# Norm, transposes and router logits by tile inside the output projection

**Trace summary.** The page is one execution under the profiler, slowest core; times in us unless marked ns, Lnnn a source line. Parts: engine busy times, 40 slices in busy tenths (PEclk is TensorE's granted clock), DMA queues, the critical chain, the costliest instruction groups (busy, mean ns, idle before and its releaser), DMA issues.

```text
span 1816.0 us, 17088 instructions
## 1 busy us (share of the span) xinstructions
PE 1568.0 (86%) x6653; PEld 876.6 (48%) x6653; DVE 488.8 (27%) x1446; ACT 305.6 (17%) x695; POOL 110.5 (6%) x176
## 2 busy tenths in 40 slices
PE   3999799999799999978999997789999746877771
PEld 3555455445455544455555445545554443444440
DVE  3207890204500031442010443641010320111013
ACT  3016001203210001143000113530100201101100
POOL 5000000001100000000000101000000010000003
PEclk9898799999999999999999999999999857998996
DMA  9960022110431425133123311001242327999995
GB/s 257 213 195 8 24 58 58 46 47 1 123 120 48 139 93 185 47 134 145 47 69 115 106 62 47 1 0 53 63 148 110 139 81 283 423 421 423 422 421 200
DMA packets 131252, 253.06 MB, mean 139 GB/s; under 512 B 9840, under 2 KB 87664, under 8 KB 116848
## 3 DMA queue, kind: packets, MB, share of 16 engines
q1 hardware_dynamic: 114352, 183.03, 28.3%
q0 software_dynamic: 16832, 69.12, 11.8%
HBM read 214.21 MB, written 37.91 MB: 139 GB/s over the span
## 4 chain that ended last, share of the span: by engine, by line
PE 72%; DMA 12%; DVE 8%; issue 3%; ACT 3%; POOL 1%; SPq 1%; DVEq 0%; ACTq 0%; POOLq 0%
PE ps L612 20%; PE ps L553 9%; PE ps L565 9%; PE ps L575 9%; DMA arena<-slot_rows 9%; PE ps L554 2%; PE ps L566 2%; PE ps L576 2%; PE ps L1072 2%; PE ps L1051 1%; PE ps L963 1%; PE ps L638 1%; DVE work_all L1505 1%; PE ps L862 1%; PE ps L1017 1%
## 5 line engine op out<-in xcount | busy, mean ns | idle before, releaser
L612 PE MATMUL ps<-bulk 128*128 128x512 f32 x848 | 372.4, 596 | 4.5 <-issue 4.5
L612 PEld LDWEIGHTS ps<-bulk 128*128 128x128 f32 x848 | 159.8, 191 | 196.4 <-issue 196.4
L565 PE MATMUL ps<-bulk 128*128 128x512 f32 x384 | 198.5, 599 | 4.5 <-DMA bulk<-in_w_in 4.5
L553 PE MATMUL ps<-bulk 128*128 128x512 f32 x384 | 198.6, 599 | 0.8 <-DVE work_all L1525 0.8
L575 PE MATMUL ps<-arena,bulk 128*128 128x512 f32 x384 | 196.7, 594 | 1.8 <-DVE arena L1563 1.8
L1051 PE MATMUL ps<-bulk,arena 128*64 128x256 f32 x1024 | 116.5, 386 | 8.9 <-DMA bulk<-in_w_exp_gate 8.1
L566 PEld LDWEIGHTS ps<-bulk 128*128 128x128 f32 x384 | 73.5, 192 | 92.9 <-issue 92.9
L554 PEld LDWEIGHTS ps<-bulk 128*128 128x128 f32 x384 | 73.5, 192 | 92.9 <-issue 92.9
L576 PEld LDWEIGHTS ps<-arena,bulk 128*128 128x128 f32 x384 | 73.0, 190 | 91.8 <-issue 91.8
L1051 PEld LDWEIGHTS ps<-bulk,arena 128*64 128x64 f32 x1024 | 82.5, 139 | 48.6 <-issue 22.1
L1072 PE MATMUL ps<-bulk,arena 128*64 128x512 f32 x256 | 71.6, 710 | 11.1 <-ACT arena L1418 11.1
(11 more groups left out here) (338 smaller groups left out, 1588.0 us busy)
## 6 DMA issues: line engine op xcount, KB each, us to landing
bulk<-in_w_exp_gate SPq DMA_DIRECT2D x32, 1024.0 KB, 22.5
bulk<-in_w_exp_up SPq DMA_DIRECT2D x32, 1024.0 KB, 24.6
bulk<-in_w_exp_down SPq DMA_DIRECT2D x32, 1024.0 KB, 23.4
bulk<-in_w_in SPq DMA_DIRECT2D x48, 512.0 KB, 5.1
bulk<-in_w_in SPq DMA_DIRECT2D x7, 2048.0 KB, 10.5
slot_rows<-arena POOLq DMA_DIRECT2D x1, 13056.0 KB, 69.4
bulk<-in_w_mem_kv SPq DMA_DIRECT2D x4, 2048.0 KB, 9.6
arena<-slot_rows SPq DMA_DIRECT2D x16, 512.0 KB, 26.0
```

Of the source, the lines that this page charges most:

```text
L553: mm(ps[b][:, 0:TP], tw[s][:, k, :], hT[:, k, 0:TP], start=k == 0, stop=k == KD - 1)
L565: mm(ps[4 * q + 1][:, 0:TP], tw[2 * q][:, k, :], hT[:, k, 0:TP], start=k == 0, stop=k == KD - 1)
L612: last = mm(ps[4 + n % 2][:, :], lhs[:, k, tok:tok + P], ring[f % 2][:, k, :], start=k == 0, stop=k == KD - 1)
```

**Timings so far.**

| what | value |
|---|---|
| median of 3 runs | 1818.38 us (1818.23 to 1819.93) |
| the profiled execution, own time | 1817.59 us |
| its span | 1816.0 us, mean granted clock 0.932 |
| TensorE matmul (PE) busy | 1568.0 us, 86% |
| VectorE (DVE) busy | 488.8 us, 27% |
| ScalarE (ACT) busy | 305.6 us, 17% |
| GpSimd (POOL) busy | 110.5 us, 6% |
| DMA | 253.06 MB, mean 139 GB/s |
| chain that ended last | PE 72%, DMA 12%, DVE 8%, issue 3%, ACT 3% |

**Task.**

```python
def layer_forward(...):
    ...
    x1 = x + merged @ w_out                     # 640 x 1024, w_out 1024 x 1024
    y = x1 + hmoe(x1, ffn_norm_g, ...)

def hmoe(x, ...):                               # 32 experts: 4 groups of 8; D_EXPERT 256
    h = rmsnorm(x, ffn_norm_g)
    g_logit = hb @ w_group_router + b_group_router          # 4 columns
    g_idx = argmax(g_logit);  g_w = softmax(g_logit)[g_idx]
    e_logit = (hb @ w_expert_router + b_expert_router)[g_idx]   # 8 of 32 columns
    top_p, top_i = lax.top_k(softmax(e_logit), 2); top_p = top_p / sum(top_p)
    hid = silu(hb @ w_exp_gate) * (hb @ w_exp_up)           # of the two experts of each token
    return (hid * combine) @ w_exp_down
```

**Change tried.** Second-half items are followed by the work of their tile. VectorE forms the norm and `h2` of tile t right behind the second add of that tile; ScalarE squares each tile by itself. TensorE transposes tile t-1 behind item t, and computes the logits of tile t-2 in the middle of item t. The logits of tile 4 go to `ps[3]`, the ranks to `ps[6]`. The expert choice runs in two calls of `route`, for tiles 0 to 3 and for tile 4; the rank matmuls of tiles 0 to 3 are released by the first, and the last tile's use a sum `hot_sum` of the first four. The row numbers are signalled before the list of overflow slots, and the router weights (`w0`, `w1`) come last. The tables on GpSimd are released by the last item instead of the last add, VectorE waits for the router's small loads ahead of the projection's first add, and expert 3 is loaded at the second signal of `pos_ok`, behind the overflow list.

```diff
--- before.py
+++ after.py
@@ -232,6 +232,7 @@
         thr = rs[:, 360:360 + M_OVER]
         ovs = rs[:, 380:380 + N_OVER]
         rowi = rs[:, 400:400 + N_OVER]
+        hot_sum = rs[:, 440:440 + NE]
         rows = rti[:, 24:24 + 2 * NT].rearrange("p (t j) -> p t j", j=2)
 
         NPAIR = NE // 2
@@ -371,6 +372,10 @@
         s_tiles = [NT - 1] + list(range(NTP))
 
         om_bank = (0, 1, 4, 5)
+
+        def lt_bank(t):
+            return ps[2][:, t * NR:(t + 1) * NR] if t < NT - 1 else ps[3][:, 0:NR]
+
         gla_tiles = [NTP] + list(range(NTP))
 
         def round_of(r):
@@ -469,7 +474,7 @@
             for e in (1, 2):
                 load_gate_up(e)
                 load_down(e)
-            sp.wait_ge(pos_ok, 1)
+            sp.wait_ge(pos_ok, 2)
             load_gate_up(3)
             load_down(3)
             sp.wait_ge(scat, 32 * NT)
@@ -999,32 +1004,56 @@
             for q in range(2):
                 pe.wait_ge(m_prod[q], 12 + 1)
             pe.wait_ge(merged_ok, 16)
-            project(("out",))
-            n = 0
-            for t in range(NT):
+
+            def h2_transposes(t):
+
                 pe.wait_ge(h2_ok, t + 1)
                 for h in range(2):
+                    n = 2 * t + h
                     if n >= 2:
                         pe.wait_ge(h2T_ok, n - 1)
                     for k in range(4):
                         last = tr(ps[n % 2][:, k * P:(k + 1) * P], h2[:, t, (4 * h + k) * P:(4 * h + k + 1) * P], ident)
                     last.then_inc(h2T_full, 1)
-                    n += 1
-            pe.wait_ge(h2T_ok, 2 * NT)
-            pe.wait_ge(rtw_in, 5 * 16)
-            for t in range(NT):
+
+            def router_logits(t):
+
+                pe.wait_ge(h2T_ok, 2 * (t + 1))
                 for k in range(KD):
-                    last = mm(ps[2][:, t * NR:(t + 1) * NR], h2T[:, k, t * P:(t + 1) * P], w_rt[:, k, :],
+                    last = mm(lt_bank(t), h2T[:, k, t * P:(t + 1) * P], w_rt[:, k, :], start=k == 0, stop=k == KD - 1)
+                if t >= NT - 2:
+                    last.then_inc(rt_full, 1)
+
+            for n in index["out"]:
+                _, f, t, c = items[n]
+                if t == 0:
+                    pe.wait_ge(ring_in[f % 2], 16 * (f // 2 + 1))
+                pe.wait_ge(*item_out(n - 2))
+                for k in range(KD):
+                    if c and k == KD // 2 and t >= 2:
+                        if t == 2:
+                            pe.wait_ge(rtw_in, 5 * 16)
+                        router_logits(t - 2)
+                    last = mm(ps[4 + n % 2][:, :], merged[:, k, t * P:(t + 1) * P], ring[f % 2][:, k, :],
                               start=k == 0, stop=k == KD - 1)
-            last.then_inc(rt_full, 1)
-
+                last.then_inc(n_full, 1)
+                if c and t:
+                    h2_transposes(t - 1)
+            router_logits(NT - 2)
+            h2_transposes(NT - 1)
+            router_logits(NT - 1)
+
+            rank = ps[6]
+            pe.wait_ge(rt_step, 1)
+            for t in range(NT - 1):
+                for s in range(t + 1):
+                    mm(rank[:, t * NE:(t + 1) * NE], before if s == t else ones, hot_both[:, s, :], start=s == 0, stop=s == t)
             pe.wait_ge(rt_step, 2)
-            for t in range(NT):
-                for s in range(t + 1):
-                    mm(ps[3][:, t * NE:(t + 1) * NE], before if s == t else ones, hot_both[:, s, :], start=s == 0, stop=s == t)
-            for s in range(NT):
-                last = mm(ps[3][:, NT * NE:(NT + 1) * NE], ones, hot_both[:, s, :], start=s == 0, stop=s == NT - 1)
-            last.then_inc(rank_full, 1)
+            t = NT - 1
+            mm(rank[:, t * NE:NT * NE], ones, hot_sum, start=True, stop=False)
+            mm(rank[:, t * NE:NT * NE], before, hot_both[:, t, :], start=False, stop=True)
+            mm(rank[:, NT * NE:(NT + 1) * NE], ones, hot_sum, start=True, stop=False)
+            mm(rank[:, NT * NE:(NT + 1) * NE], ones, hot_both[:, t, :], start=False, stop=True).then_inc(rank_full, 1)
             pe.wait_ge(pos_ok, 1)
 
 
@@ -1387,19 +1416,26 @@
             gates(U_MERGE[2], 2)
 
 
-            act.wait_ge(x1_ok, 2 * NT)
-            for t in range(NT):
+            def h2_squared(t):
+
+                act.wait_ge(x1_ok, NT + t + 1)
                 go(h2[:, t, :], x1[:, t, :], ACT.Square, accum_out=ssf[:, t:t + 1]).then_inc(ssf_ok, 1)
-            n = 0
-            for t in range(NT):
+
+            def h2_transposed(t):
+
                 for h in range(2):
-                    act.wait_ge(h2T_full, n + 1)
-                    go(h2T[:, 4 * h:4 * h + 4, t * P:(t + 1) * P], ps[n % 2][:, :].rearrange("p (k t) -> p k t", k=4),
+                    act.wait_ge(h2T_full, 2 * t + h + 1)
+                    go(h2T[:, 4 * h:4 * h + 4, t * P:(t + 1) * P], ps[h][:, :].rearrange("p (k t) -> p k t", k=4),
                        ACT.Copy).then_inc(h2T_ok, 1)
-                    n += 1
-            act.wait_ge(rt_step, 1)
+
+            h2_squared(0)
+            for t in range(1, NT):
+                h2_squared(t)
+                h2_transposed(t - 1)
+            h2_transposed(NT - 1)
+            act.wait_ge(rt_step, 3)
             go(ge5, gs5, ACT.Exp).then_inc(act_step, 1)
-            act.wait_ge(rt_step, 3)
+            act.wait_ge(rt_step, 4)
             go(rs5[7], rs5[6], ACT.Exp).then_inc(act_step, 1)
 
 
@@ -1765,63 +1801,77 @@
 
             dve.wait_ge(kv_out, 64)
             dve.wait_ge(xr_in, 64)
+            gmax, gsum, gw, gidx, m1, m2, dm, e2, i1, i2, den, rden, w0, w1, p0, p1 = rs5[0:16]
+
+            def ffn_normed(t):
+
+                dve.wait_ge(ssf_ok, t + 1)
+                rstd(rsf[:, t:t + 1], ssf[:, t:t + 1], D)
+                v.scalar_tensor_tensor(h2[:, t, :].rearrange("q (k p) -> q k p", k=KD), x1[:, t, :].rearrange("q (p k) -> q k p", k=KD),
+                                       rsf[:, t:t + 1], g_ffn.rearrange("q (p k) -> q k p", k=KD), ALU.mult, ALU.mult).then_inc(h2_ok, 1)
+
+            def route(t0, t1):
+
+                nt = t1 - t0
+
+                def per(x, w):
+                    return x[:, t0:t1].unsqueeze(2).to_broadcast([P, nt, w])
+
+                def first_index(out, x, top, w):
+
+                    c = r_tmp[:, t0:t1, 0:w]
+                    link(v.tensor_tensor(c, x, per(top, w), ALU.not_equal))
+                    link(v.scalar_tensor_tensor(c, c, 1000.0, iota_e[:, t0:t1, 0:w], ALU.mult, ALU.add))
+                    link(v.tensor_reduce(out[:, t0:t1], c, AX_X, ALU.min))
+
+                l, e, h0, h1 = lt[:, t0:t1, :], elm[:, t0:t1, :], hot0[:, t0:t1, :], hot1[:, t0:t1, :]
+                src = ps[2][:, 0:nt * NR] if t0 == 0 else ps[3][:, 0:NR]
+                link(v.tensor_tensor(l, src.rearrange("p (t c) -> p t c", t=nt), b_rt.unsqueeze(1).to_broadcast([P, nt, NR]), ALU.add))
+                link(v.tensor_reduce(gmax[:, t0:t1], l[:, :, 0:NG], AX_X, ALU.max))
+                first_index(gidx, l[:, :, 0:NG], gmax, NG)
+                link(v.tensor_tensor(r_tmp[:, t0:t1, :], iota_g[:, t0:t1, :], per(gidx, NE), ALU.not_equal))
+                link(v.scalar_tensor_tensor(e, r_tmp[:, t0:t1, :], NEG, l[:, :, NG:NR], ALU.mult, ALU.add))
+                link(v.tensor_reduce(m1[:, t0:t1], e, AX_X, ALU.max))
+                first_index(i1, e, m1, NE)
+                link(v.tensor_tensor(h0, iota_e[:, t0:t1, :], per(i1, NE), ALU.is_equal))
+                link(v.scalar_tensor_tensor(e, h0, 3 * NEG, e, ALU.mult, ALU.add))
+                link(v.tensor_reduce(m2[:, t0:t1], e, AX_X, ALU.max))
+                first_index(i2, e, m2, NE)
+                link(v.tensor_tensor(h1, iota_e[:, t0:t1, :], per(i2, NE), ALU.is_equal))
+                last = v.tensor_tensor(hot_both[:, t0:t1, :], h0, h1, ALU.add)
+                if t0 == 0:
+                    link(last)
+                    last = v.tensor_reduce(hot_sum, hot_both[:, 0:nt, :].rearrange("p t e -> p e t"), AX_X, ALU.add)
+                last.then_inc(rt_step, 1)
+
+            dve.wait_ge(rtw_in, 80)
             for n in index["out"]:
                 _, f, t, c = items[n]
                 dve.wait_ge(n_full, n + 1)
                 v.tensor_tensor(x1[:, t, c * BANK:(c + 1) * BANK], ps[4 + n % 2][:, :], xr[:, t, c * BANK:(c + 1) * BANK], ALU.add)\
                     .then_inc(x1_ok, 1)
-            dve.wait_ge(rtw_in, 80)
-            dve.wait_ge(ssf_ok, NT)
-            rstd(rsf[:, 0:NT], ssf[:, 0:NT], D)
-            for t in range(NT):
-                v.scalar_tensor_tensor(h2[:, t, :].rearrange("q (k p) -> q k p", k=KD), x1[:, t, :].rearrange("q (p k) -> q k p", k=KD),
-                                       rsf[:, t:t + 1], g_ffn.rearrange("q (p k) -> q k p", k=KD), ALU.mult, ALU.mult).then_inc(h2_ok, 1)
+                if c:
+                    ffn_normed(t)
+
+            dve.wait_ge(rt_full, 1)
+            dve.wait_ge(pool_step, 2 + N_TABLES)
```

(39 more changed lines are left out.)

**Effect.** Run time went down by 1.3%.

| | before | after |
|---|---|---|
| median | 1818.31 us (1817.38 to 1819.93, 4 runs) | 1793.93 us (1793.06 to 1799.80, 4 runs) |
| ratio, 95% interval | | 0.9865 (0.9849 to 0.9881) |
| the profiled execution, own time | 1817.59 us | 1799.80 us |
| its span | 1816.0 us | 1798.1 us |

The change is 24.4 us faster by the medians. The profiled execution is the longest of its four. Its surplus lies ahead of the change: VectorE's last 128x512 product of the merge, just before the projection, starts at 1364.05 us in it and at 1355.10 in the trace before, with the same instructions up to there, and from 1100 to 1200 us TensorE's granted clock was 0.85 against 0.97. In the seven traces of this study that product starts anywhere from 1355.10 to 1364.05.

What follows compares the result with a forecast made beforehand. It took a chain of waits from last projection matmul to first scatter as the bound, no engine busy throughout: 59.7 - 23.6 - 8.4 = 27.7 us, less 2 for hand-overs, gives 1792.5 us, range 1786.5 to 1800.

Steps and rivals of the forecast that it cites:

- the 2 us taken off for hand-overs: Between projection and first scatter: 2 us subtracted from the 27.7 us by which the scatter was to move.
- Added to the projection: TensorE, full in the projection, pays 8.4 us: three tiles' logits 4.8, four tiles' transposes at 0.9 less: three times 1.2, 3.6.
- What stays behind it: Last add to first scatter: 6.6 one tile, 5.6 and 4.2 choices, 1.8 rank matmuls, 5.4 positions; sum 23.6 us.
- The shift of the scatter: First scatter after the projection: earlier by 59.7 - 23.6 - 8.4 = 27.7 us, before 2 off for hand-overs.
- That the shift is kept to the end: From scatter to kernel end: the same bytes start earlier, so the end moves too; 1792.5 us expected.
- The forecast's two reasons: Expert loads: experts 1 and 2 (6 MB, 15 us) load before the scatter; afterwards computed pairs release loads, queues full at 421 GB/s.
- The other side, 1827 us: Behind the projection: chain hardly shorter, TensorE's 8.4 us paid in full, about 1827 us; slower given 0.02.

**Why the prediction was right.**

The forecast was 1792.5 us with a range of 1786.5 to 1800; the kernel took 1793.93. The mechanism was as forecast. That the number came within 1.5 us is partly luck: the 2 us taken off for hand-overs stood where only 0.2 were lost, and 1.2 that the forecast had not foreseen were lost elsewhere.

**The main cause.** The stretch between the last add of the output projection and the first scatter of rows to the experts is a chain of hand-overs between TensorE, ScalarE and VectorE, and the change takes most of it off the path in two ways. Norm, transposes and logits of four of the five tiles go under or into the projection: with this move alone the kernel took 1805.08 us against 1820.06, 15.0 us less (13.1 to 22.4 by the ratio). The choice for four tiles runs while the last tile is finished, the rank matmul instructions behind the last choice go from 40 to 8, and the overflow list goes behind the scatter's signal: with these alone it took 1811.78 us, 8.3 us less (6.6 to 12.9). Together that is 23.3 of the 24.4 us. In the traces, counted from the start of the projection to the scatter, the two parts alone give 24.7 of 27.5 us; the other 2.7 come only with both, since only then do the last tile's transposes, and not its logits alone, run beside the choice for the first four. In the traces of before and after the wait from the last add to the scatter went from 59.7 to 24.2 us, while the projection grew by 8.0.

**Added to the projection, forecast 8.4 us.** It measured 8.0. Three tiles' logits took 1.71 us each, where halving the 3.2 of before had given 1.6; three tiles' transposes took 0.87 each, less than the 1.2 taken from the later transposes of gathered rows.

**What stays behind it, forecast 23.6 us.** It measured 24.2: up to the end of the last `h2` 6.3 (forecast 6.6), the choice for four tiles 6.1 (5.6), that for the last 4.1 (4.2), the last rank matmuls 1.9 (1.8), positions 5.4 (5.4). The last tile's logits were to hide beside the choice for four tiles and missed it by 0.4 us, since at half clock its transposes and logits took 1.98 and 3.63 us. The 3.2 us a tile of before were an average over a stretch whose first part still had full clock (rows below, under the clock). The timeline of VectorE in the kernel after shows the wait in brackets:

```profile
1450.96 0.30 DVE L1829 TENSOR_TENSOR bulk<-ps,bulk 128x144 f32<-128x144 f32 x1
...
1456.66 0.37 DVE L1844 TENSOR_REDUCE rs<-bulk 128x32 f32<-128x128 f32 x1
1457.42 0.20 DVE L1829 TENSOR_TENSOR bulk<-ps,bulk 128x36 f32<-128x36 f32 x1 [0.39 <-PE ps L1023]
```

**The shift of the scatter, forecast 27.7 us, less 2 for hand-overs.** The scatter came 27.5 us earlier as counted from the projection's start, so ahead of it only 0.2 of the 2 us were lost: they were a guess that stood at the wrong place. Behind it 1.2 us were lost. From the scatter's start to the first transposes of gathered rows, the three kernels that keep the list of overflow slots ahead of the signal took 26.0 to 26.3 us, the four with the new order 27.2 to 27.5. So signalling the row numbers ahead of the overflow list, which starts the scatter 2.1 us earlier, keeps about 0.9 of them. The first scatter instruction took 1.47 us instead of 1.07, and the last one's rows landed in 12.0 us instead of 11.1. What lengthened them was not separated: the overflow steps on VectorE now run beside them, and expert 3's loads are now issued 1.85 us behind the first scatter and not 0.27 ahead of it.

**That the shift is kept to the end.** It was: from those transposes to the end all seven traces have 301.4 to 303.4 us, with scatters from 1465.7 to 1488.8 us. With five VectorE operations added ahead of the row numbers, the scatter of the changed kernel came 6.3 us later; from it to the first transposes it was 27.5 us, from those to the end 302.9, so nothing was absorbed, and the kernel took 1807.24 us (ratio 0.9922 against 0.9865). The forecast's two reasons hold too. The loads of experts 1 and 2 were to be over before the scatter: from 1445 to 1468 us the queues moved 6.3 MB (274 GB/s over 23 us), and the scatter starts at 1468.97. And behind the first pairs the queues were to run alike: over 240 us they moved 395 GB/s before and 396 after. Counted from VectorE's merge ahead of the projection, the trace after is 26.9 us shorter than the one before, inside the interval of the ratio (21.6 to 27.5 us); 24.4 is the difference of the medians, and the rest is within their scatter.

**The other side, 1827 us.** This rival had the chain hardly shorter, because the last tile still needs every step, and the projection longer by all that goes into it. The projection does pay in full, 8.0 us, but what the last tile needs is less than half of what five tiles needed.

**The clock as the cause.** In the kernel before, 14.4 of the 16.1 us of logits ran at half clock, so a rival is that the clock is what the move gives. Part of it is: a tile's logits take 1.71 us inside the projection and 3.2 on average behind it, which for three tiles is 4.5 us, an estimate from these two figures; no run isolates it. One way of having the clock without the move failed: in the kernel before, with twelve matmuls of 128x512 added where TensorE had waited, the logits took 16.2 us as ever and the kernel 1821.12 us against 1819.76. The trace of the kernel before shows why filling the wait did not help: the clock had come back by itself and fell later. Over the last transposes and the first logits, with TensorE busy 3.25 of 5.60 us, the clock was 1.00; it was 0.50 over the rest of the logits, with TensorE busy throughout:

```profile
1443.80:1449.40 5.60, 3.25 (x26) 2.56 (x24) 2.87 (x2) 3.90 (x7) 0.00 (x0) 1.00 0.23 95
1450.20:1464.60 14.40, 14.40 (x68) 14.32 (x68) 0.00 (x0) 0.00 (x0) 0.00 (x0) 0.50 0.00 0
```

Nor must the logits stand inside the projection: with those of tiles 0 to 2 put back behind it, into TensorE's wait for the last tile, the scatter came 2.6 us earlier still, though the times (ratio 0.9842, 0.9813 to 0.9871, against 0.9865 for the change) do not separate the two.

**What to carry to other kernels.**

Where a stage follows a long matmul loop as a chain of small hand-overs, ask which of its steps need only one tile, put those behind that tile's own item, and count what the last tile still needs; that, and not the work moved, is what remains. Work that goes into a full engine is paid there (here 7.7 us of it made the projection 8.0 us longer), so price it at that place's clock and look first for the engine's own wait behind the loop as a place for it. An early signal is worth what its consumer makes of it: measure on to the next stage before counting it.

**What the runs showed of the hardware.**

The granted clock fell while TensorE was never idle. With the logits of four tiles in one row (weight loads of 128x128, matmuls of 128x36), it was 1.00 for the first 5.1 us and 0.58 in the next 3.5, with PE and weight loads busy 3.50 of 3.50 us. In the kernel before it was 1.00 over 5.6 us in which TensorE was busy for 3.25, and 0.50 over 14.4 us of logits, busy for 14.40. With matmuls added ahead of its transposes it was 1.00 where the logits began and 0.50 over the last 14.8 us of them, busy for 14.75. The same logits, one tile's at a time between matmuls of 128x512, ran at 1.00 (34.70 of 34.70 us busy). The Trainium skill, in the page "TensorE: Matmul & The Clock Gate", section "What's actually happening", says that the clock is set by how busy the array has been recently and lists the low level for the idle array. The rows at 0.58 and 0.50 with next to no idle time do not agree with idleness as the only reason, and here they decide. What of these instructions the chip counts was not measured.

By the trace with the late scatter, a VectorE product of two 128x1024 float32 operands without transposed access took 1.24 us; the `h2` operation on as many elements, which reads both operands in another order than they lie in and also scales by a number of each row, takes 2.08. Which of the two differences costs the 0.84 us was not separated.
